# A hybrid decoder step on one core: operands of three stage joints loaded and split at other places, and waits per bank

## The chip, the cores and the metric

The kernel runs on 1 core of one Trainium2 chip. The time is the device time of one execution in microseconds, as a median over runs.

## The reference, cut to what matters

One layer of a decoder, for a prompt of 2048 tokens and 8 sequences of 4 new tokens (2080 columns together), D_MODEL 1024, D_FF 3072:

```python
h = rmsnorm(x, p['g_mix'])
z = h @ p['w_in']
xa, ga, q, k, v = jnp.split(z, [...], axis=-1)
ya = rg_lru(causal_dwconv(xa_ext, ...), ...) * jax.nn.gelu(ga)
yb = attend(partial_rope(q), partial_rope(k), v)     # three dilated patterns, combined
x = x + jnp.concatenate([ya, yb], axis=-1) @ p['w_out']
h = rmsnorm(x, p['g_ffn'])
uf = h @ p['w_ffn_gate']
uc = causal_dwconv(uf_ext, p['conv_f_w'], p['conv_f_b'])
x = x + (jax.nn.gelu(uc) * (h @ p['w_ffn_up'])) @ p['w_ffn_down']
```

and a last RMSNorm. All data are float32.

## The kernel before

**Stages.** Tokens lie along the free axis, channels on the 128 partitions. Phase A computes `w_in`, the RG-LRU and the rotation in five chunks of 416 tokens; attention follows in 48 blocks (`BLOCKS`, order 0, 1, 2 for the three dilations, `cur.idx` 0 to 47); then the output projection, five chunks `c` of eight weight tiles `d` (`t = 8 * c + d`); then gate and up; then down in five chunks. Each float32 operand is split into a high part (`ScalarE` copy to fp32r) and a low part (`VectorE` subtraction), and each product is three matmuls: hi by hi, hi by lo, lo by hi. So for every operand ScalarE makes `*_hi`, VectorE waits for it and makes `*_lo`, and TensorE waits for that.

**Output projection.** For each chunk SP loads `ya` and `yb` of the chunk (`load_y`: chunk 0 to `x1[0]`, the others to `y_in`), ScalarE and VectorE split it (`split_y`, eight pieces `k`, ahead of the loop for chunk 0, in tiles 5 to 7 of the chunk before for the others). A weight tile goes through `stage` (four buffers, `load_tile`), `split_hi` and `split_lo` (three tiles ahead) and takes 24 matmuls of 416 columns into bank `t % 4`. VectorE drains it into `x1` (`evacuated`), ScalarE squares it, VectorE adds the squares up, TensorE sums them over partitions with a matrix of ones (`mean_square_c`), and in the next chunk `root`, `rstd_of` and `normed` turn `x1` into `h`, which `store_h` writes to DRAM from ScalarE's queue. A chunk of `x1` is written over again two chunks later, when its `h` is stored (`h_stored`).

**Gate and up.** The tokens are taken in three pairs of 2 x 348 (`PAIR_AT`, pair 2 overlaps pair 1), and for each of `FT` = 24 feature tiles the 2 x 2 block product of (gate, up) with (first half, second half) by seven products instead of eight: a macro `m`, 72 in all. The moving operands are B11, B21, B22 (parts of `hp`, the loaded pair of `h`) and T1 to T4 (`sum_t`: sums of them); the weights are halves of the gate and up tiles and their sums (`sum_s`). Product `k` of a macro has 12 matmuls of 348 columns and takes moving operand `MOVING[k]`; products 2 and 5 of a macro lag into the next. Products add into three banks A, B, X of the macro's parity; between them ScalarE copies a bank out (`copy_p1`, `copy_p5`, `copy_u2`, to `p1s`, `p5s`, `u2s`) so that the next product may add to it. VectorE adds copies and banks to the four quadrants (`c11`, `c12`, `c22`, product 2 for the fourth), ScalarE and VectorE run the convolution taps and the gelu. GpSimd copies convolution halos (`halo`, `keep`). The copies `p1s` of macro 0 lie in memory that holds chunk 3 of `x1`, so `copy_p1(0)` waits for `h_stored` of chunk 3; `gx` and `gs` lie where the last squares were, so `halo(0)` and `c11(0)` wait for the last mean square (`fms_ready`).

**Order.** Every engine runs one list, written out by hand in the loops over `i` (macro) and `k` (product step) below, and waits in that order. SP's queue issues nearly all loads in one order too: a wait in front of one load holds all behind it. `split_moving` splits an operand for a pair; `HANDOVER` places the seven splits around the macro where a pair begins, at (macro offset, step), and `FIRST` places those of the first pair that are not done in the last chunk of the projection. `EV_DOWN` is the count of `evacuated` of a bank when the projection is over.

## Time and profile before

| | |
|---|---|
| time, median of 3 runs | 2750.04 us (2747.08 to 2751.41) |
| the profiled execution's own time | 2747.07 us |
| its span | 2745.4 us |
| TensorE matmul busy | 2615.8 us (95%), 15584 instructions |
| VectorE busy | 2099.3 us (76%) |
| ScalarE busy | 1519.9 us (55%) |
| GpSimd busy | 477.0 us (17%) |
| granted TensorE clock, mean | 0.977 of full speed |

Busy shares are of the span and hide where the gaps lie. Matmuls are pipelined, so that busy time counts overlap once and an engine that is busy all the time may still run at the lower clock; the number of matmuls in a window tells more. A wait is read from both sides: who was late, and what that engine had stood behind.

### The profile page before, as it was taken

The numbers are of one execution on the slowest core, as the hardware profiler recorded it, in microseconds if no ns is written. First come the engines' busy times: TensorE is split into PE (matmuls) and PEld (weight loads), VectorE is DVE, ScalarE is ACT, GpSimd is POOL, SyncE is SP. The second block draws the span as 40 slices with busy tenths as digits, with TensorE's granted clock in tenths as the row PEclk, the third lists the DMA queues.
The fourth block names the chain that finished last, engine by engine and source line by source line (L and its number), as shares of the span: only waits on it lengthen the run. The fifth ranks groups of instructions, "written<-read, shape, count | busy, mean of one in ns | idle before, by whom it ended". The sixth has DMA issues, their size and how long they took to land.

```text
span 2745.4 us, 44297 instructions
## 1 busy us (share of the span) xinstructions
PE 2615.8 (95%) x15584; PEld 2543.3 (93%) x15584; DVE 2099.3 (76%) x3894; ACT 1519.9 (55%) x2983; POOL 477.0 (17%) x616
## 2 busy tenths in 40 slices
PE   8999999788899989979999999999999899999998
PEld 7899999777789989979999999999999899999997
DVE  7999998688777768799898888888888735455463
ACT  6766776577567744355555555555555524334241
POOL 1343344478313410000000000000000000000000
PEclk9999999889899999989999999999999999999999
DMA  5344344367573458833432243323533365456432
GB/s 179 121 165 162 130 152 152 129 215 243 185 261 115 121 190 291 294 116 135 148 104 96 98 148 110 107 83 104 184 107 109 104 250 190 165 210 219 165 115 96
DMA packets 192440, 430.43 MB, mean 157 GB/s; under 512 B 20980, under 2 KB 117108, under 8 KB 188132
## 3 DMA queue, kind: packets, MB, share of 16 engines
q1 hardware_dynamic: 145312, 367.55, 38.6%
q10 hardware_dynamic: 44676, 51.62, 5.7%
q0 software_dynamic: 2240, 8.52, 0.8%
q8 instruction: 122, 2.00, 0.3%
q14 instruction: 90, 0.74, 0.1%
HBM read 350.47 MB, written 77.17 MB: 156 GB/s over the span
## 4 chain that ended last, share of the span: by engine, by line
PE 75%; DVE 13%; DMA 4%; issue 4%; ACT 2%; POOL 1%; SPq 0%; ACTq 0%; DVEq 0%; POOLq 0%
PE bank L2381 11%; PE bank L2382 11%; PE bank L2383 11%; PE bank L2105 10%; PE bank L2106 10%; PE bank L2107 10%; PE bank L2183 4%; PE bank L2212 2%; PE bank L2195 2%; DVE w_lo L1265 2%; DMA stage<-in_w 1%; DMA qb<-query_rows 1%; PE bank L2211 1%; DVE xT L1273 1%; DVE d L1428 1%
## 5 line engine op out<-in xcount | busy, mean ns | idle before, releaser
L2381 PE MATMUL bank<-b_hi,w_hi 128*128 128x348 f32 x2016 | 653.8, 324 | 33.0 <-ACT u2s L1143 17.4
L2383 PE MATMUL bank<-b_hi,w_lo 128*128 128x348 f32 x2016 | 651.0, 323 | 0.0
L2382 PE MATMUL bank<-b_lo,w_hi 128*128 128x348 f32 x2016 | 650.6, 323 | 0.0
L2381 PEld LDWEIGHTS bank<-b_hi,w_hi 128*128 128x128 f32 x2016 | 381.8, 189 | 36.0 <-issue 31.6
L2382 PEld LDWEIGHTS bank<-b_lo,w_hi 128*128 128x128 f32 x2016 | 381.5, 189 | 0.2 <-issue 0.2
L2383 PEld LDWEIGHTS bank<-b_hi,w_lo 128*128 128x128 f32 x2016 | 381.0, 189 | 0.0
L2105 PE MATMUL bank<-ff_hi,w_hi 128*128 128x416 f32 x960 | 340.4, 355 | 7.2 <-DVE ff_lo L1818 7.2
L2106 PE MATMUL bank<-ff_lo,w_hi 128*128 128x416 f32 x960 | 337.2, 351 | 0.0
L2107 PE MATMUL bank<-ff_hi,w_lo 128*128 128x416 f32 x960 | 335.4, 349 | 0.0
L1174 ACT ACTIVATE w_hi<-stage 128x1024 fp32r<-128x1024 f32 x120 | 126.9, 1058 | 338.1 <-PE bank L2107 308.4
L2105 PE MATMUL bank<-h_hi,w_hi 128*128 128x416 f32 x800 | 286.5, 358 | 19.1 <-DVE h_lo L1278 19.1
L1823 DVE TENSOR_TENSOR w_lo<-stage,w_hi 128x1024 fp32r<-128x1024 f32 x120 | 146.9, 1225 | 202.8 <-ACT w_hi L1174 202.7
L2107 PE MATMUL bank<-h_hi,w_lo 128*128 128x416 f32 x800 | 284.2, 355 | 0.0
L2106 PE MATMUL bank<-h_lo,w_hi 128*128 128x416 f32 x800 | 281.5, 352 | 0.0
L1057 ACT ACTIVATE w_hi<-s_sum 128x512 fp32r<-128x512 f32 x288 | 181.0, 630 | 176.6 <-PE bank L2383 168.9
L1673 DVE TENSOR_TENSOR w_lo<-s_sum,w_hi 128x512 fp32r<-128x512 f32 x288 | 197.7, 688 | 47.6 <-ACT w_hi L1057 39.1
L1057 ACT ACTIVATE w_hi<-stage 128x512 fp32r<-128x512 f32 x216 | 136.2, 632 | 167.8 <-PE bank L2383 164.2
L1265 DVE TENSOR_TENSOR w_lo<-stage,w_hi 128x1024 fp32r<-128x1024 f32 x140 | 191.6, 1368 | 37.1 <-ACT w_hi L713 36.6
L897 ACT ACTIVATE pm<-pm,st 128x256 f32<-128x256 f32 (+1 forms) x384 | 173.0, 451 | 61.6 <-DVE st L1448 52.4
L1448 DVE CUSTOM_DVE_ANT_0 pm<-bank,band 128x256 f32<-128x256 f32 (+1 forms) x384 | 124.5, 362 | 89.9 <-PE bank L2183 89.1
L2105 PEld LDWEIGHTS bank<-ff_hi,w_hi 128*128 128x128 f32 x960 | 180.4, 188 | 10.6 <-issue 8.5
L2107 PEld LDWEIGHTS bank<-ff_hi,w_lo 128*128 128x128 f32 x960 | 180.7, 188 | 2.8
(281 smaller groups left out, 5439.0 us busy)
## 6 DMA issues: line engine op xcount, KB each, us to landing
stage<-in_w SPq DMA_DIRECT2D x404, 512.0 KB, 3.3
past<-in_past SPq DMA_DIRECT2D x32, 1152.0 KB, 6.9
ff_in<-gated_rows SPq DMA_DIRECT2D x15, 1664.0 KB, 10.0
gated_rows<-ucb SPq DMA_DIRECT2D x72, 174.0 KB, 1.9
vb<-out_v SPq DMA_DIRECT2D x48, 256.0 KB, 3.0
attention_rows<-ob SPq DMA_DIRECT2D x32, 264.0 KB, 2.1
oc<-attention_rows SPq DMA_DIRECT2D x16, 528.0 KB, 3.9
hp<-normed_rows SPq DMA_DIRECT2D x3, 2784.0 KB, 12.5
```

Of the source, the lines that this page charges most:

```text
L897: ins = e.activation(v, v, ACT.Exp, bias=st[:, b.n, 0, 2 * t + hd:2 * t + hd + 1], scale=-1.0, accum_out=st[:, b.n, 1, 2 * t + hd:2 * t + ...
L1057: e.activation(half(w_hi, q), raw_weight(i, k), ACT.Copy).then_inc(hi_ready, 1)
L1174: e.activation(w_hi[s][:], stage[s][:], ACT.Copy).then_inc(hi_ready, 1)
L1265: e.tensor_tensor(w_lo[s][:], stage[s % STAGE][:], w_hi[s][:].bitcast(F32), ALU.subtract).then_inc(lo_ready, 1)
L1673: e.tensor_tensor(half(w_lo, q), raw_weight(i, k), half(w_hi, q).bitcast(F32), ALU.subtract).then_inc(lo_ready, 1)
L1823: e.tensor_tensor(w_lo[s][:], stage[s][:], w_hi[s][:].bitcast(F32), ALU.subtract).then_inc(lo_ready, 1)
L2105: e.matmul(out, w_hi[s][:, k], hi, start=start, stop=False)
L2106: e.matmul(out, w_hi[s][:, k], lo, start=False, stop=False)
L2107: return e.matmul(out, w_lo[s][:, k], hi, start=False, stop=stop)
L2381: e.matmul(out, hi, b_hi[j][:, kb], start=begins and kb == 0, stop=False, skip_group_check=True)
L2382: e.matmul(out, hi, b_lo[j][:, kb], start=False, stop=False, skip_group_check=True)
L2383: last = e.matmul(out, lo, b_hi[j][:, kb], start=False, stop=kb == KH - 1, skip_group_check=True)
```

## The change

It does the following.

- **Chunk 0 of the projection.** It is loaded to a buffer of its own (`y_first`, where `hp` will be) from ScalarE's queue at block 42, and split in blocks 46 and 47, one piece in each of the four steps of a block. `y_in` for the other chunks moves to where the `t_sum` will be.
- **First pair of `h`.** `load_pair` moves from SP's queue to GpSimd's. The load for pair 0 waits for the split of chunk 0 and for the stored `h` of chunks 0 and 1; it was behind the split of the last chunk.
- **Last chunk of the projection.** The splits of B11, B21, T1 and T2 are in tiles 1, 3, 5, 6 (`EARLY`; B11, B21, T1 in 5, 6, 7 and T2 in macro 0 before), the sums 0, 1, 2 of `sum_t` in tiles 0, 4, 7 (`EARLY_SUM`; 0 and 1 in tiles 6 and 7 and 2 in macro 0 before), both behind the drain of the tile on VectorE. `normed` runs two pieces a tile over tiles 3 to 6, as in the other chunks (four a tile before), and `store_h(3)` is in tile 7 instead of 5.
- **Side tables.** `cf` and `sf` are loaded behind the first four weight tiles of gate and up, not behind two.
- **Waits per bank.** The first product into each of the banks 0 to 3 in macros 0 and 1 waits for the drain of that bank; before, product 0 waited for all four. The wait for `o_out` is gone.
- **Last mean square.** It is behind product 4 of macro 0 on TensorE, not behind product 1.
- **Bank copies first.** In every macro `copy_p1`, `copy_p5` and `copy_u2` stand in front of the weight split of their step on ScalarE, and `gelu_first` moves from step 4 to step 5, behind `copy_u2`.

```diff
+BANK = (0, 1, 0, 2, 0, 2, 0)
-FIRST = {(0, 0): T2, (0, 3): T3, (0, 4): T4, (0, 6): B22}
+FIRST = {(0, 3): T3, (0, 4): T4, (0, 6): B22}
+EARLY = {1: B11, 3: B21, 5: T1, 6: T2}
+EARLY_SUM = {0: 0, 4: 1, 7: 2}
...
-        y_in = place("y_in", at_hp, [P, KD, C])
+        y_first, y_in = place("y_first", at_hp, [P, KD, C]), place("y_in", at_sums, [P, KD, C])
@@ SP @@
-            load_y(0, x1[0])
...
-                if t == CHUNKS * W_OUT - 2:
-                    e.wait_ge(ml_ready, y_split(CHUNKS - 1, KD - 1))
-                    load_pair(0)
...
             for m in range(2):
                 load_gate(m)
                 load_up(m)
-                if m == 0:
-                    e.wait_ge(h_stored, 16 * (CHUNKS - 1))
-                    e.dma_start(cf[:], a["conv_f"]).then_inc(cf_loaded, 16)
-                    e.dma_start(sf[:], a["state_f"]).then_inc(cf_loaded, 16)
+            e.wait_ge(h_stored, 16 * (CHUNKS - 1))
+            e.dma_start(cf[:], a["conv_f"]).then_inc(cf_loaded, 16)
+            e.dma_start(sf[:], a["state_f"]).then_inc(cf_loaded, 16)
@@ ScalarE, attention @@
+                    if cur.idx >= 46:
+                        if (cur.idx, t) == (46, 0):
+                            e.wait_ge(y_loaded, 32)
+                            e.wait_ge(q_copied, 48)
+                        split_y(0, 4 * (cur.idx - 46) + t)
...
+                if cur.idx == 42:
+                    for s in range(2):
+                        e.wait_ge(ya_stored[s], 16 * 2 * CHUNKS)
+                        e.wait_ge(yt_stored[s], 32)
+                    e.wait_ge(smp_stored, 16)
+                    e.wait_ge(past_used, 32)
+                    e.dma_start(y_first[:, 0:JT], a["ya"][:, :, cols(0)]).then_inc(y_loaded, 16)
+                    e.dma_start(y_first[:, JT:], a["yb"][:, :, cols(0)]).then_inc(y_loaded, 16)
@@ ScalarE, projection @@
-                if c and d == (7 if c + 1 < CHUNKS else 5):
+                if c and d == 7:
                     store_h(c - 1)
-                if c == CHUNKS - 1 and d in (5, 6, 7):
+                if c == CHUNKS - 1 and d in EARLY:
                     e.wait_ge(tile_done, N_OUT + W_OUT * (CHUNKS - 1))
-                    split_moving(0, {5: B11, 6: B21, 7: T1}[d], 0)
+                    split_moving(0, EARLY[d], 0)
@@ ScalarE, gate and up @@
                 for k in range(7):
+                    if k == 1 and i < MACROS:
+                        copy_p1(i)
+                    if k == 4 and i < MACROS:
+                        copy_p5(i)
+                    if k == 5 and i < MACROS:
+                        copy_u2(i)
                     if has_product(i, k) and number_of(i, k) + HI_AHEAD < PRODUCTS:
                         split_weight(number_of(i, k) + HI_AHEAD)
                     if k == 1 and 0 <= i - 2:
                         gelu_second(i - 2)
-                    if k == 1 and i < MACROS:
-                        copy_p1(i)
-                    if k == 4 and i < MACROS:
-                        copy_p5(i)
                     if k == 2 and i < MACROS:
                         tap0_first(i)
-                    if k == 4 and i < MACROS:
+                    if k == 5 and i < MACROS:
                         gelu_first(i)
-                    if k == 5 and i < MACROS:
-                        copy_u2(i)
@@ VectorE, attention @@
+                    if cur.idx >= 46:
+                        if (cur.idx, t) == (46, 0):
+                            e.wait_ge(q_copied, 48)
+                        if (cur.idx, t) == (47, 0):
+                            e.wait_ge(qk_done, 4 * 48)
+                            e.wait_ge(k_stored, 16 * CHUNKS)
+                        split_y(0, 4 * (cur.idx - 46) + t)
@@ VectorE, projection @@
-                    for j in ((), (), (0,), (1,))[t % W_OUT - 4]:
-                        sum_t(0, j)
-                per = 2 if c + 1 < CHUNKS else 4
+                per = 2
-                if c == CHUNKS - 1 and d in (5, 6, 7):
-                    split_moving(0, {5: B11, 6: B21, 7: T1}[d])
...
                 e.tensor_tensor(x1[c % 2][:, d], bank[t % 4][:, 0:C], xs[t % 2][:], ALU.add).then_inc(evacuated[t % 4], 1)
+                if c == CHUNKS - 1:
+                    if d in EARLY_SUM:
+                        sum_t(0, EARLY_SUM[d])
+                    if d in EARLY:
+                        split_moving(0, EARLY[d])
@@ VectorE, gate and up @@
-                    if i == 0 and k in (1, 2):
-                        sum_t(0, k + 1)
+                    if (i, k) == (0, 1):
+                        sum_t(0, 3)
@@ GpSimd @@
+            e.wait_ge(ml_ready, y_split(0, KD - 1))
+            load_pair(0)
...
+                if i % FT == 8 and i < 2 * FT:
+                    p = i // FT
+                    e.wait_ge(ml_ready, b_split(p, B22))
+                    e.wait_ge(summed_t, 4 * p + 4)
+                    load_pair(p + 1)
@@ TensorE @@
-                    if k == 0 and m == 0:
-                        for b in range(4):
-                            e.wait_ge(evacuated[b], EV_DOWN)
-                        e.wait_ge(o_out, 48)
+                    if begins and m < 2 and 3 * u + BANK[k] < 4:
+                        e.wait_ge(evacuated[3 * u + BANK[k]], EV_DOWN)
...
-                    if (i, k) == (0, 1):
+                    if (i, k) == (0, 4):
                         mean_square_c(CHUNKS - 1, ssf)
```

## Rows read from the trace of the kernel before

**Rows 1.** What TensorE waited for, whole span: us in total, times, longest.

```profile
PE bank L2381 <- ACT u2s L1143: 17.4, 5, 5.8
PE bank L2381 <- DVE x L1741: 11.4, 1, 11.4
```

**Rows 2.** Windows: length, busy us (instructions) of each engine, TensorE clock, DMA share, GB/s.

```profile
955.00:964.20 9.20, 9.20 (x70) 8.59 (x69) 7.09 (x26) 7.00 (x23) 4.00 (x11) 1.00 0.39 118
...
1132.40:1168.90 36.50, 36.50 (x192) 35.52 (x190) 24.12 (x33) 11.97 (x17) 0.00 (x0) 1.00 0.80 289
...
1196.48:1202.00 5.52, 5.52 (x21) 5.52 (x22) 5.38 (x7) 3.28 (x4) 0.00 (x0) 0.57 0.00 0
1202.00:1500.00 298.00, 297.97 (x1871) 297.71 (x1870) 265.62 (x520) 173.91 (x337) 21.69 (x88) 1.00 0.35 120
1512.39:1517.00 4.61, 4.61 (x21) 4.61 (x22) 4.61 (x7) 2.42 (x4) 0.77 (x3) 0.69 0.00 0
```

**Rows 3.** Timeline where attention ends: start, us, instruction, [idle before, releaser].

```profile
978.31 3.63 ACT L994 ACTIVATE y_hi<-x 128x416 fp32r<-128x416 f32 x8 [6.71 <-DMA x<-mixed_attention]
...
979.73 0.69 PE L2105 MATMUL bank<-y_hi,w_hi 128*128 128x416 f32 x1 [5.95 <-DVE y_lo L1621]
```

**Rows 4.** Timeline of the projection's last chunk and of macro 0.

```profile
1151.63 1.06 ACT L713 ACTIVATE w_hi<-stage 128x1024 fp32r<-128x1024 f32 x1 [8.53 <-DMA stage<-in_w]
...
1163.42 1.26 ACTq L1010 DMA_DIRECT2D normed_rows<-x  x1
...
1170.84 0.33 SPq L639 DMA_DIRECT2D cf<-in_conv_f  x1
...
1180.34 0.63 PE L2381 MATMUL bank<-b_hi,w_hi 128*128 128x348 f32 x1 [11.41 <-DVE x L1741]
...
1185.96 0.86 PE L2328 MATMUL bank<-ssf,ones 128*128 128x416 f32 x2
...
1189.48 0.64 ACT L1106 ACTIVATE uca<-gx,cf 128x316 f32<-128x316 f32 x1
...
1196.48 0.63 PE L2381 MATMUL bank<-b_hi,w_hi 128*128 128x348 f32 x1 [5.83 <-ACT u2s L1143]
```

**Rows 5.** Timeline where pair 1 takes over.

```profile
1509.63 0.49 ACT L1132 ACTIVATE uca<-uca 128x348 f32<-128x348 f32 x1 [2.56 <-DVE uca L1744]
...
1512.39 0.63 PE L2381 MATMUL bank<-b_hi,w_hi 128*128 128x348 f32 x1 [5.40 <-ACT u2s L1143]
...
1516.69 0.51 DVE L1773 TENSOR_TENSOR upb<-bank,p5s 128x348 f32<-128x348 f32 x1
```

**Rows 6.** VectorE's groups by line, 1132.4 to 1199 us: busy us, mean ns, idle before.

```profile
L1639 DVE TENSOR_TENSOR b_lo<-hp,b_hi 128x1392 fp32r<-128x1392 f32 x4 | 6.4, 1603 | 1.4 <-ACT b_hi L1020 1.4
L1265 DVE TENSOR_TENSOR w_lo<-stage,w_hi 128x1024 fp32r<-128x1024 f32 x5 | 6.1, 1224 | 3.5 <-ACT w_hi L713 3.5
L1741 DVE TENSOR_TENSOR x<-bank,xs 128x416 f32<-128x416 f32 x9 | 5.3, 587 | 7.4 <-DMA xs<-in_x 3.0 <-DMA normed_rows<-x 2.3 <-PE bank L2107 2.2
...
L1634 DVE SCALAR_TENSOR_TENSOR x<-x,gains,rstd 128x416 f32<-128x416 f32 x8 | 4.7, 645 | 0.0
...
L1626 DVE RECIPROCAL rstd<-rstd 128x416 f32<-128x416 f32 x1 | 2.7, 2747 | 0.0
```

**Rows 7.** ScalarE's groups by line, the same stretch.

```profile
L1057 ACT ACTIVATE w_hi<-s_sum 128x512 fp32r<-128x512 f32 x7 | 4.2, 619 | 3.5 <-DVE s_sum L1682 3.5
L1020 ACT ACTIVATE b_hi<-t_sum 128x1392 fp32r<-128x1392 f32 x3 | 4.0, 1347 | 0.0
...
L1143 ACT ACTIVATE u2s<-bank 128x348 f32<-128x348 f32 x1 | 0.4, 442 | 0.0
```

**Rows 8.** DMA issues, whole span: count, KB each, median us to landing.

```profile
hp<-normed_rows SPq DMA_DIRECT2D x3, 2784.0 KB, 12.5
...
xs<-in_x ACTq DMA_DIRECT2D x40, 208.0 KB, 3.6
...
mixed_lru<-d POOLq DMA_DIRECT2D x20, 208.0 KB, 3.0
```

More of the change, by code:

```diff
@@ L574, in _, with load_y @@
             attention_loads()
+            def load_y(c):
+                e.dma_start(y_in[:, 0:JT], a["ya"][:, :, cols(c)]).then_inc(y_loaded, 16)
+                e.dma_start(y_in[:, JT:], a["yb"][:, :, cols(c)]).then_inc(y_loaded, 16)
             e.wait_ge(k_stored, 16 * CHUNKS)
-            for s in range(2):
-                e.wait_ge(ya_stored[s], 16 * 2 * CHUNKS)
-                e.wait_ge(yt_stored[s], 32)
-            def load_y(c, to):
-                e.dma_start(to[:, 0:JT], a["ya"][:, :, cols(c)]).then_inc(y_loaded, 16)
-                e.dma_start(to[:, JT:], a["yb"][:, :, cols(c)]).then_inc(y_loaded, 16)
-            def load_pair(p):
-                e.wait_ge(h_stored, 16 * (2 if p == 0 else CHUNKS))
-                e.dma_start(hp[:], a["h"][:, :, PAIR_AT[p]:PAIR_AT[p] + 2 * HALF]).then_inc(hp_loaded, 16)
-            e.wait_ge(q_copied, 48)
-            e.wait_ge(smp_stored, 16)
-            load_y(0, x1[0])
             e.wait_ge(qk_done, 4 * 48)
@@ L596, in _ @@
             e.wait_ge(c_free, 1)
-            load_y(1, y_in)
+            load_y(1)
             for t in range(W_OUT, CHUNKS * W_OUT):
-                if t == CHUNKS * W_OUT - 2:
-                    e.wait_ge(ml_ready, y_split(CHUNKS - 1, KD - 1))
-                    load_pair(0)
                 load_tile(N_OUT + t, t % STAGE, T_OUT + t % W_OUT)
@@ L604, in _ @@
                     e.wait_ge(ml_ready, y_split(t // W_OUT, KD - 1))
-                    load_y(t // W_OUT + 1, y_in)
+                    load_y(t // W_OUT + 1)
             def load_stage(n, t):
@@ L669, in _ @@
                     load_up(i + 2)
-                if i % FT == 8 and i < 2 * FT:
-                    p = i // FT
-                    e.wait_ge(ml_ready, b_split(p, B22))
-                    e.wait_ge(summed_t, 4 * p + 4)
-                    load_pair(p + 1)
                 if i == 2 * FT + 8:
@@ L922, in combine_exp, with split_y @@
                 e.activation(ce[:], ce[:], ACT.Exp, scale=-1.0).then_inc(cm_exp, 1)
+            def split_y(c, k):
+                e.activation(y_hi[c % 2][:, k], (y_in if c else y_first)[:, k], ACT.Copy).then_inc(mh_ready, 1)
             def body(cur, nxt):
@@ L990, in _ @@
             attention(body)
-            def split_y(c, k):
-                e.activation(y_hi[c % 2][:, k], (y_in if c else x1[0])[:, k], ACT.Copy).then_inc(mh_ready, 1)
             def load_x(t):
@@ L1072, in _ @@
             e.wait_ge(tile_done, N_A)
-            e.wait_ge(y_loaded, 32)
-            for k in range(KD):
-                split_y(0, k)
             for t in range(CHUNKS * W_OUT):
@@ L1572, in copy_out, with split_y @@
                 e.tensor_copy(ob[b.n % 2][:, 0:D_ATT], bank[out_bank(b)][:]).then_inc(o_out, 1)
+            def split_y(c, k):
+                e.wait_ge(mh_ready, y_split(c, k))
+                e.tensor_tensor(y_lo[c % 2][:, k], (y_in if c else y_first)[:, k], y_hi[c % 2][:, k].bitcast(F32),
+                                ALU.subtract).then_inc(ml_ready, 1)
             def body(cur, nxt):
@@ L1615, in _ @@
             combine_max(15, 3)
-            def split_y(c, k):
-                e.wait_ge(mh_ready, y_split(c, k))
-                e.tensor_tensor(y_lo[c % 2][:, k], (y_in if c else x1[0])[:, k], y_hi[c % 2][:, k].bitcast(F32),
-                                ALU.subtract).then_inc(ml_ready, 1)
             def rstd_of(q):
@@ L1704, in _ @@
             e.wait_ge(tile_done, N_A)
-            for k in range(KD):
-                split_y(0, k)
             for t in range(CHUNKS * W_OUT):
@@ L2063, in _, with load_pair @@
             e.sem_inc(c_free, 1)
+            def load_pair(p):
+                e.wait_ge(h_stored, 16 * (2 if p == 0 else CHUNKS))
+                e.dma_start(hp[:], a["h"][:, :, PAIR_AT[p]:PAIR_AT[p] + 2 * HALF]).then_inc(hp_loaded, 16)
+            e.wait_ge(ml_ready, y_split(0, KD - 1))
+            load_pair(0)
             def halo(m):
@@ L2353, in _ @@
                     p, u = m // FT, m % 2
-                    A, B, X = (bank[3 * u + j][:, 0:HALF] for j in range(3))
-                    out = (A, B, A, X, A, X, A)[k]
+                    out = bank[3 * u + BANK[k]][:, 0:HALF]
                     j = MOVING[k]
+                    begins = k in (0, 1, 3)
                     e.wait_ge(lo_ready, N_GU + q + 1)
                     e.wait_ge(ml_ready, b_split(p, j))
-                    if k == 0 and m == 0:
-                        for b in range(4):
-                            e.wait_ge(evacuated[b], EV_DOWN)
-                        e.wait_ge(o_out, 48)
+                    if begins and m < 2 and 3 * u + BANK[k] < 4:
+                        e.wait_ge(evacuated[3 * u + BANK[k]], EV_DOWN)
                     if k == 0 and m >= 2:
```

1 line of the change is left out of this document (removed).

## The prediction, made before the changed kernel was run

> **What bounds the kernel now.** The page's busy shares come first: TensorE is busy for 95% of the span, so only its gaps can give time back. The chain view then names what ended them, and the list of what TensorE waited for prices them: 11.4 us once behind the sum that drains the last bank of the output projection, 17.4 us in five waits behind `u2s` [rows 1]. The windows show the cost next to a full machine: between 1202 and 1500 us TensorE runs 1871 matmuls in 298.0 us, 6.28 per us, with VectorE busy for 265.6 us of them (89%) [rows 2]. Behind a long gap it also runs slower: 21 matmuls in 5.52 us at a granted clock of 0.57 from 1196.48, and 21 in 4.61 us at 0.69 from 1512.39. Those would take 3.3 us at full rate, so such a start costs 2.2 and 1.3 us [rows 2]. Last, the timelines of the four joints show why each gap is there.
>
> **Joint 1, attention to output projection.** The first matmul of the projection starts at 979.73 after 5.95 idle us. The eight pieces of `y_hi` began at 978.31, after ScalarE had waited 6.71 us for chunk 0 to land [rows 3]. The change loads chunk 0 at block 42, some 30 us before its use (a block of attention takes 9.2 us), and splits it in blocks 46 and 47. It removes the gap of 6.0 us and the slow start (1.4 us, an estimate from the two starts priced above), 7.4 us together. It adds four `y_hi` (3.63 us / 8 = 0.45 us each [rows 3]) and four `y_lo` (at most a sum of the same shape, 0.59 us [rows 6]) to each of two blocks, and two DMA issues to ScalarE's queue in block 42. ScalarE is busy for 7.00 of 9.2 us in such a block and goes to 8.8. VectorE is at 7.09 and goes to about 9.2 [rows 2], before any wait of its own; in this place it stands behind ScalarE, which stands behind GpSimd's combination. Block 47 has three mask steps fewer, so VectorE catches up. I put the slip of TensorE at 1 us, with 0 and 5 as bounds (all hidden; all four `y_lo` of both blocks exposed). Gain 6.3 us. Tile 8 waits for the split of chunk 1, which depends on stores that follow TensorE; its wait stays.
>
> **Joint 2, output projection to gate and up.** Take S as TensorE's start of the last chunk: the projection ends at 1180.34 - 11.41 = 1168.93 [rows 4], eight tiles take 36.5 us [rows 2], so S = 1132.4. Before, one load of 2784 KB from SP's queue stood ahead of the weight tiles: ScalarE sat for 8.53 us on a tile until 1151.63, and VectorE never caught up [rows 4]. Product 0 asked for all four banks and so for the very last sum. Product 6 then waited until 1196.48, S + 64.1, for `u2s` [rows 4].
>
> Now VectorE in the last chunk: five full weight splits (1.22 us), six half ones (half of that and a bit, 0.68), eight drains (0.587) and as many sums of squares of the same shape, one reciprocal (2.75), eight `normed` (0.645), four `b_lo` (1.60) and three `t_sum` of the same shape, three `s_sum` shaped like a half split [rows 6]: 6.1 + 4.1 + 9.4 + 2.7 + 5.2 + 6.4 + 4.8 + 2.0 = 40.7 us of busy time against 36.5. Consecutive ones overlap by near 0.1 us, about 37 for the lot, but the first drain waits some 5 us for a store. Laid out tile by tile I get the last drain at S + 39.5, 3 us after TensorE's end. With a wait per bank that costs nothing: product 0 needs only the drain of tile 4 of the chunk (S + 25), products 1 and 3 those of tiles 5 and 6 (S + 31, S + 36).
>
> What is late next is `copy_p1(0)`, now first in ScalarE's queue and bound to the store of chunk 3. That store moves from tile 5 to tile 7: its issue comes after the drain of tile 6, S + 36.5, and it lands 7.4 us later (issued at 1163.42; SP's queue, held for it, moved on at 1170.84 [rows 4]); with the copy (0.44 us [rows 7]) S + 45.3. Three products of 12 matmuls end at S + 42.2, so product 4 waits 3.1 us. Behind it now stands the mean square (it was behind product 1), and `halo(0)`, `c11(0)` and ScalarE's first tap wait for that. From the mean square at 1185.96 to the tap at 1189.48 took 3.5 us, with a late copy between; without it 2.3. Then ScalarE does in order: tap 0.64, weight half 0.62, T3 1.35, copy 0.44, weight half 0.62, T4 1.35, copy_u2 0.44 [rows 4, 7], 5.5 us, less 0.7 of overlap. T3's low half on VectorE (1.60) lies beside it. So product 6 starts at 45.3 + 1.9 + 2.3 + 4.8 = S + 54.3, and a half-speed stretch as before adds 1 us to what it already had: S + 55.3. Gain 64.1 - 55.3 = 8.8, of which I keep 8. Bounds: 3 us (store lands 5 us later) and 12 us (VectorE never late, no first wait). The load of the cf and sf tables behind all four weight loads costs nothing: it lands before the mean square.
>
> The 2784 KB load goes to GpSimd's queue, from when chunk 1 is stored. That store goes out at the end of chunk 2, S - 36.5, and takes 7.4 us, so the load starts 29 us ahead of S. Such a load takes 12.5 us in the median [rows 8]; the traffic falls on an otherwise half free stretch; weight tiles have two or three tiles of slack (9 to 14 us). I price this at nothing, with 3 us as the bound: if the tiles come late, drains slip. GpSimd's issues go with transfers of 208 KB that land in 3.0 us, beside 3.6 us for the same size from ScalarE's queue, with VectorE at work beside both [rows 8]: its queue is no slower. The Trainium skill ("DMA: Bandwidth & Descriptors", § SWDGE vs HWDGE vs iDMA) says GpSimd's transfers need rings that it writes in SBUF, out of which VectorE can lock it while in a 2-port mode. By that rule the load would come late, which is rival E.
>
> **Joints 3 and 4, between pairs.** At 1512.39 TensorE had waited 5.40 us for `u2s`. ScalarE had stood for 2.56 us at the gelu, ahead of T1's split and the copy [rows 5]. With the gelu behind the copy, `u2s` can come at T1 (1.35) + 0.44 us after product 4, near 1508.8, 3.6 us sooner. But VectorE is then the limit: `upb` for the third product on came only at 1516.69 [rows 5], and I see about 1 us of its idle time ahead of that go away. Between 1.0 and 3.6 I take 1.5, plus 1.3 us of slow clock, as the gap is short now: 2.8 us, twice, 5.5 us. Bounds 2 and 12.
>
> **Everything else at nothing.** The bank copies each move ahead of one weight half (0.62 us) in macros in which TensorE never waits; ScalarE splits seven products ahead, so the weight is early by over 10 us. If that cover were gone each of 72 macros would pay up to 0.4 us (rival D). The BANK table names the same banks.
>
> **The sum.** 6.3 + 8 + 5.5 = 19.8 us, off 2747.07 us, the profiled execution's own time (span 2745.4): 2727.3. The median of the runs shown is 3.0 us above that execution, so 2730.
>
> **Rivals.**
> A. Nothing slips and both pair joints lose their gap and slow start: 7.4 + 12 + 12 = 31, 2719. For it: the waits for `u2s` have ScalarE's order as their visible cause. Against: VectorE is at 89% and gets no less work.
> B. The gain of joint 2 turns into the new chain: store 5 us late, VectorE bound at the pairs. 5 + 3 + 2 = 10, 2740. For it: VectorE's sum exceeds TensorE's.
> C. The split in attention doesn't do what it says: VectorE, at 9.2 of 9.2 us, pushes the last blocks out by what it saves. 0.5 + 8 + 5.5 = 14, 2736.
> D. Slower: copies first delay weights where VectorE is the tight engine, a price per macro. 0.44 us (one copy) in each of 72 macros is 32 us, and 32 - 20 = 12 slower, 2762. It decides from 20 / 72 = 0.28 us per macro. Against: not one wait for a weight in the long windows.
> E. The pair's load comes late from GpSimd's queue. VectorE needs it at S + 5. So it can land 34 us after its earliest issue, where such a load takes 12.5, before anything waits; each further us delays the first sum and T1 by one, and 20 more make it even: about 2750. For it stands no row of this kernel.
>
> **How the numbers follow.** Forecast 0.54, A 0.14, B 0.14, C 0.08, D 0.05, E 0.05. The likeliest case alone spans 2722 to 2738. The range 2716 to 2742 takes in A, B and C and leaves out D, E and the tails, under 2 in 10. A measurement of this kernel tells no less than 0.2% (5.5 us) from no change. Faster by more: all of the first four but the far ends, 0.87; within it 0.07 (E, tail of B); slower 0.06 (D, tail of E).
>
> **What would show it.** First projection matmul within 1.5 us of attention's last, with clock 1.0. A wait of about 3 us at product 4 of macro 0 behind the copy, and one near 7 us at product 6 behind `u2s`. Waits for `u2s` at the pairs of 1 to 2 us, waits for `upb` or `c22` in their place. The projection to gate/up distance 9 us shorter. The prediction is wrong if TensorE waits for `pm` or `pt` in blocks 46 and 47 for over 3 us, if waits for `w_lo` appear between the joints, or if the store of chunk 3 lands later than 10 us.

## The result, and the profile after

The changed kernel takes 2743.41 us in the median of 12 runs (2737.94 to 2752.19), the kernel before 2749.62 us beside it (12 runs, 2747.08 to 2751.69). The ratio is 0.9979, with a 95% interval of 0.997 to 0.9988: 6.2 us faster where 20 were forecast, and outside the range. Both profiled executions can be laid beside each other at fixed instructions. The span falls by only 3.5 us (2745.4 to 2741.9), but 2.7 us of that comparison lie in phase A and the first 32 blocks of attention, which the change doesn't touch: block 32 began at 831.46 before and at 834.20 after, and between 826.3 and 837.2 in all 14 profiled executions of this study. Another 0.9 us are lost from the last macro on (587.0 us to the end before, 587.8 after), where nothing was changed. So stretches are compared here, not ends:

| stretch (from and to its first matmuls) | before | after | gain | forecast |
|---|---|---|---|---|
| block 46 to the projection's chunk 2 (joint 1) | 99.92 | 101.64 | -1.7 | 6.3 |
| the last chunk, S, to macro 2 (joint 2) | 82.46 | 75.21 | 7.3 | 8 |
| macros 22 to 26 (joint 3) | 64.04 | 64.00 | 0.0 | 2.8 |
| macros 46 to 50 (joint 4) | 63.57 | 61.98 | 1.6 | 2.7 |

These are single profiles, so it matters how well a stretch repeats where the code is the same. From block 46 to the first projection matmul it is 21.6 us in the changed kernel and in four more profiles (experiments 4 to 7 below). The last chunk to macro 2 takes 75.4 to 78.8 us in eight more (1 to 4, 7 and 9 to 11): the changed kernel's 75.2 is the best of nine, and the gain there is 3.7 to 7.3 us.

First what TensorE waited for in the changed kernel, whole span, to be read against [rows 1]. The 11.4 us behind the last sum are gone, those for `u2s` fell from 17.4 to 12.7, those for `upb` grew from 2.9 to 6.7, and the wait for `p1s` is new.

```profile
PE bank L2390 <- ACT u2s L1137: 12.7, 5, 6.2
...
PE bank L2390 <- DVE upb L1773: 6.7, 5, 1.9
...
PE bank L2390 <- ACT p1s L1146: 4.5, 1, 4.5
```

Then windows of the changed kernel, columns as in [rows 2]: blocks 46 and 47 up to attention's end, the three us after it, the last chunk, and the two pair joints.

```profile
960.68:982.07 21.39, 15.69 (x111) 13.91 (x111) 14.38 (x43) 12.38 (x39) 7.84 (x22) 0.94 0.35 106
982.25:985.25 3.00, 3.00 (x11) 2.87 (x11) 2.94 (x5) 0.00 (x0) 1.05 (x1) 0.50 0.00 0
...
1136.24:1172.66 36.42, 36.42 (x192) 35.76 (x191) 31.03 (x40) 16.08 (x22) 0.00 (x0) 1.00 0.68 225
1479.19:1543.19 64.00, 57.56 (x338) 56.54 (x337) 55.78 (x93) 37.99 (x65) 2.96 (x11) 0.95 0.27 89
1810.93:1872.91 61.98, 56.03 (x338) 55.01 (x337) 54.35 (x86) 36.81 (x62) 1.82 (x6) 0.97 0.28 92
```

The same 111 matmuls of blocks 46 and 47 took 15.4 us before (957.94 to 973.35). Here they take 21.4, so the gap of 5.95 us at [rows 3] has moved into attention, and the slow start is still there (clock 0.50). Next the timeline of block 47 in the changed kernel (start, length, engine, idle before and releaser).

```profile
970.00 1.49 POOL L2016 TENSOR_TENSOR ob<-ob,oc 128x512 f32<-128x512 f32 x1 [3.42 <-DVE ob L1477]
...
970.97 0.97 DVE L1571 TENSOR_TENSOR y_lo<-y_first,y_hi 128x416 fp32r<-128x416 f32 x1
971.87 0.68 DVE L1566 COPY ob<-bank 128x512 f32<-128x512 f32 x1
...
972.69 0.41 PE L2223 MATMUL bank<-vb,pt 128*128 128x64 f32 x2 [1.52 <-DVE ob L1566]
...
974.54 0.17 DVE L1468 TENSOR_TENSOR cm<-cm,st 128x8 f32<-128x8 f32 x1
974.94 0.36 POOL L2000 TENSOR_TENSOR ce<-oc,cm 128x8 f32<-128x8 f32 x2 [3.45 <-DVE cm L1468]
...
975.49 0.22 ACT L905 ACTIVATE ce<-ce 128x24 f32<-128x24 f32 x1 [3.31 <-POOL ce L2000]
975.62 0.53 ACT L909 ACTIVATE y_hi<-y_first 128x416 fp32r<-128x416 f32 x1
...
976.28 0.59 DVE L1571 TENSOR_TENSOR y_lo<-y_first,y_hi 128x416 fp32r<-128x416 f32 x1 [1.57 <-ACT y_hi L909]
...
979.27 0.59 DVE L1571 TENSOR_TENSOR y_lo<-y_first,y_hi 128x416 fp32r<-128x416 f32 x1 [1.83 <-ACT y_hi L909]
...
980.52 0.69 PE L2223 MATMUL bank<-vb,pt 128*128 128x64 f32 x2 [1.75 <-DVE pt L1453]
```

A ring runs through three engines once per block: VectorE's `cm`, GpSimd's differences, ScalarE's exponential, GpSimd's weights, VectorE's reciprocal. ScalarE stood 3.31 us for its turn and `y_hi` stood behind it, so VectorE stood 1.57 us for `y_hi`; 3 us later it stood 1.83 us for the next one, which ScalarE had behind `yt` and the issue of its store. The next copies of `pt` were queued behind both. The waits of VectorE for `y_hi` from 955 to 985 us add up to 6.6, in four. In the 21.4 us it worked for 14.4 and waited for 7.0; in the 15.4 us before it had worked for 10.7.

Joint 2 in the changed kernel, the timeline that answers to [rows 4].

```profile
1107.92 0.95 POOL L2067 DMA_DIRECT2D hp<-normed_rows  x1 [115.23 <-DMA normed_rows<-x]
...
1147.26 0.59 DVE L1736 TENSOR_TENSOR x<-bank,xs 128x416 f32<-128x416 f32 x1 [4.95 <-DMA normed_rows<-x]
...
1177.22 0.54 ACTq L1007 DMA_DIRECT2D normed_rows<-x  x1
...
1183.38 0.46 ACT L1146 ACTIVATE p1s<-bank 128x348 f32<-128x348 f32 x1 [0.80 <-DMA normed_rows<-x]
...
1183.98 0.40 PE L2390 MATMUL bank<-b_hi,w_hi 128*128 128x348 f32 x1 [4.50 <-ACT p1s L1146]
...
1194.00 0.44 ACT L1137 ACTIVATE u2s<-bank 128x348 f32<-128x348 f32 x1
1194.46 1.28 ACT L1126 ACT_TABLE_LOAD   x1
...
1194.59 0.63 PE L2390 MATMUL bank<-b_hi,w_hi 128*128 128x348 f32 x1 [6.20 <-ACT u2s L1137]
```

Macro 0 begins at 1173.23 without a wait. With S = 1136.24, the chunk's first matmul, the late copy is at S + 47 and product 6 at S + 58.4. By the same mark S was 1131.78 before, and product 6 at S + 64.7: 6.4 us were won up to it, and 0.9 between it and macro 2. The pair's load goes out at S - 28 and nothing waits for it.

Pair 1's takeover in the changed kernel, against [rows 5]: every wait of TensorE.

```profile
1506.02 0.40 PE L2390 MATMUL bank<-b_hi,w_hi 128*128 128x348 f32 x1 [1.81 <-ACT u2s L1137]
1513.86 0.40 PE L2390 MATMUL bank<-b_hi,w_hi 128*128 128x348 f32 x1 [1.86 <-DVE upb L1773]
1524.10 0.40 PE L2390 MATMUL bank<-b_hi,w_hi 128*128 128x348 f32 x1 [0.83 <-ACT u2s L1137]
1532.02 0.40 PE L2390 MATMUL bank<-b_hi,w_hi 128*128 128x348 f32 x1 [1.94 <-DVE upb L1773]
```

Before, the wait of 5.40 us was also one of four in these macros (the others 1.21 for `w_lo`, 1.04 for `upb`, 0.63 for `u2s`), 8.3 us together. Now they add up to 6.4, yet the stretch is as long as it was.

### The profile page after: what moved, and what is told of

The parts are those of the page before. It is cut to its first block, busy times and chain, and to the rows that moved or that the text cites. A ratio compares the mean times of both kernels' runs of the same rounds, so it can differ in the third digit from the quotient of the medians.

```text
span 2741.9 us, 44298 instructions
## 1 busy us (share of the span) xinstructions
PE 2620.7 (96%) x15584; PEld 2546.6 (93%) x15584; DVE 2101.8 (77%) x3894; ACT 1519.7 (55%) x2983; POOL 476.1 (17%) x619
## 4 chain that ended last, share of the span: by engine, by line
PE 74%; DVE 14%; DMA 4%; issue 4%; ACT 2%; POOL 1%; SPq 0%; ACTq 0%; DVEq 0%; POOLq 0%
PE bank L2390 11%; PE bank L2391 11%; PE bank L2392 11%; PE bank L2117 10%; PE bank L2118 10%; PE bank L2119 10%; PE bank L2195 4%; PE bank L2224 2%; PE bank L2207 2%; DVE w_lo L1259 2%; PE bank L2223 1%; DVE xT L1267 1%; DVE d L1422 1%; DMA normed_rows<-x 1%; DMA rope<-in_rope 1%
## 5 line engine op out<-in xcount | busy, mean ns | idle before, releaser
L2390 PE MATMUL bank<-b_hi,w_hi 128*128 128x348 f32 x2016 | 653.1, 324 | 24.0 <-ACT u2s L1137 12.7
L880 ACT ACTIVATE pm<-pm,st 128x256 f32<-128x256 f32 (+1 forms) x384 | 173.0, 452 | 63.5 <-DVE st L1442 54.9
L2117 PEld LDWEIGHTS bank<-ff_hi,w_hi 128*128 128x128 f32 x960 | 180.5, 188 | 10.7 <-issue 8.5
L2118 PEld LDWEIGHTS bank<-ff_lo,w_hi 128*128 128x128 f32 x960 | 181.2, 189 | 1.5 <-issue 0.6
## 6 DMA issues: line engine op xcount, KB each, us to landing
hp<-normed_rows POOLq DMA_DIRECT2D x3, 2784.0 KB, 14.3
```

The source lines that it names most:

```text
L880: ins = e.activation(v, v, ACT.Exp, bias=st[:, b.n, 0, 2 * t + hd:2 * t + hd + 1], scale=-1.0, accum_out=st[:, b.n, 1, 2 * t + hd:2 * t + ...
L2117: e.matmul(out, w_hi[s][:, k], hi, start=start, stop=False)
L2118: e.matmul(out, w_hi[s][:, k], lo, start=False, stop=False)
L2390: e.matmul(out, hi, b_hi[j][:, kb], start=begins and kb == 0, stop=False, skip_group_check=True)
```

## The experiments

All edits but the last are made to the changed kernel; "timed" is the median of the runs beside the kernel before on the same chip, with the ratio to it and its interval. The first four ran beside a before of 2750.46 us, the next four beside 2749.52, then three beside 2748.67. The intervals leave some 4 us of doubt on the difference of two such ratios, so what differs by less is read from the profiles.

**1. All splits of chunk 0 behind attention, the load kept early.**

```
-  (both bodies) if cur.idx >= 46: ... split_y(0, 4 * (cur.idx - 46) + t)
+  (ScalarE and VectorE, behind e.wait_ge(tile_done, N_A))
+            for k in range(KD):
+                split_y(0, k)
```

> The changed kernel, with chunk 0 still loaded at block 42, but all eight y_hi and y_lo made behind attention. Theory 1 (the splits inside blocks 46 and 47 cost TensorE what they save; only the wait for the load was worth removing): blocks 46 and 47 take 15.4 us again as in the kernel before, the first projection matmul comes 1.0 to 1.5 us behind attention's last, and the kernel is 5 us faster than the changed one, about 11 us or 0.4% faster than before. Rival (the early load itself, its two issues in ScalarE's queue or its traffic, delays attention): blocks 42 to 47 stay late by several us, and the kernel is no faster than the changed one.

Timed 2741.41 us, 0.9972 (0.996 to 0.9983). Its blocks 46 and 47:

```profile
959.64:974.65 15.01, 13.99 (x111) 13.18 (x111) 10.34 (x35) 8.73 (x31) 6.71 (x21) 1.00 0.33 107
```

Attention is back to 15.0 us, and TensorE then stands 3.6 us for the first `y_lo`, where I had expected 1.0 to 1.5. From block 46 to the first projection matmul it is 18.9 us, against 21.6 in the changed kernel and 21.8 before. By the profiles the early load is worth 2.9 us there, and the splits inside attention lose 2.7 of them. The median is 2.0 us below the changed kernel's, not the 5 expected, and that is within the doubt.

**2. Only the low halves behind attention** (VectorE's loop moved, ScalarE's left).

> The changed kernel with y_hi in blocks 46 and 47 but y_lo behind attention. Theory 1a (VectorE is what lacks time or waits: its busy 7.1 of 9.2 us plus 2.1 for y_lo plus waits for ScalarE): attention ends about where it did in the kernel before, plus 0 to 1 us, and the gap to the projection is 1 us; 4 to 5 us faster than the changed kernel. Rival 1b (ScalarE's queue is what lacks time: y_hi stands ahead of the exponentials): blocks 46 and 47 still take 19 us or more.

Timed 2741.99 us, 0.998 (0.9967 to 0.9993). Attention's end after 16.5 us, then 2.8 us for `y_lo`: 19.7 us. ScalarE's eight pieces cost 1.5 us inside attention, VectorE's eight with their waits the other 4.9. The gap of 1 us and the gain of 4 to 5 us that I had expected did not come: 2.8 us, and 1.4 by the medians.

**3. The low halves one step late.**

```
-                        split_y(0, 4 * (cur.idx - 46) + t)
+                        if (cur.idx, t) != (46, 0):
+                            split_y(0, 4 * (cur.idx - 46) + t - 1)
...
             e.wait_ge(tile_done, N_A)
+            split_y(0, KD - 1)
```

> The changed kernel with each y_lo one step behind its y_hi (the last one behind attention), so that VectorE never stands waiting for ScalarE's y_hi, while its busy time is the same. Theory 1c (the loss is VectorE's 6.6 us of waiting for y_hi in blocks 46 and 47): the slip of attention falls from 6.0 us to 1 or 2 us. Theory 1d (the loss is busy time, 9.2 of 9.2 us): the slip stays at 4 us or more.

Timed 2736.73 us, 0.9954 (0.9937 to 0.9971; 6 runs). Blocks 46 and 47:

```profile
952.80:970.51 17.71, 15.39 (x111) 14.14 (x111) 14.07 (x43) 12.26 (x39) 7.94 (x22) 0.94 0.35 106
```

No wait for `y_hi` is left, the two blocks take 17.7 us, and the projection's first matmul comes 0.2 us behind attention's last one: 17.9 us. Against the changed kernel that is 3.7 us in the profile. The slip against the kernel before is 2.3 us, near theory 1c's 1 to 2 and not 1d's 4 or more. The median is 6.7 us below the changed kernel's, more than the profile accounts for here.

**4. Low halves of the pairs cut** (leaves out three of the four blocks of each `b_lo` in pairs 1 and 2).

```
+                n = 1 if p else KH
-                e.tensor_tensor(b_lo[j][:], raw_operand(j), ...
+                e.tensor_tensor(b_lo[j][:, 0:n], raw_operand(j)[:, 0:n], ...
```

> The changed kernel, but for pairs 1 and 2 VectorE makes only the first of four blocks of each low half (14 splits of 1.6 us become 0.5 us; the rest of the low halves is left as it was, so this part of the computation is not done). ScalarE's work and order are the same. Theory 2 (the joints between pairs are bound by VectorE's work): both joints lose most of their gaps, 6 to 8 us each with the slow clock, and the kernel is 8 us or more faster than the changed one. Rival (ScalarE's order sets them: u2s behind b_hi): the gaps behind u2s stay, and the gain is under 4 us in both together.

Timed 2724.87 us, 0.9908 (0.9889 to 0.9928; 4 runs), 18.5 us below the changed kernel, as theory 2 had it (8 or more). Its joints stand below, beside those of experiment 7.

**5. ScalarE's old order of copies and gelu** put back, all else changed. **6. The mean square behind product 3** of macro 0, not product 4. **7. High halves of the pairs cut** on ScalarE (three of the four blocks of each `b_hi` left out). **8. Experiments 3 and 6 together**, with the last `t_sum` moved behind `c11(0)`.

```
5  copy_p1, copy_p5 behind split_weight; gelu_first at k == 4, ahead of copy_u2
6 -                    if (i, k) == (0, 4):
6 +                    if (i, k) == (0, 3):
                         mean_square_c(CHUNKS - 1, ssf)
7 +                n = 1 if p else KH
7 -                e.activation(b_hi[j][:], raw_operand(j), ACT.Copy)...
7 +                e.activation(b_hi[j][:, 0:n], raw_operand(j)[:, 0:n], ACT.Copy)...
8 -                    if (i, k) == (0, 1):
8 +                    if (i, k) == (0, 2):   (behind c11(i))
                         sum_t(0, 3)
```

> The changed kernel with ScalarE's old order in gate and up: bank copies behind the weight split of their step, the gelu in step 4. Theory 2 (the joints between pairs are bound by VectorE's work, so ScalarE's order moves only which wait shows): macros 22 to 26 take 64.0 us as in both kernels, macros 46 to 50 go from 62.0 back to 63.6 us, the opening macro is 1 to 2 us later because the gelu's table load stands before copy_u2 again; 2 to 4 us slower than the changed kernel. Rival (copies first is worth what was forecast, 2.8 us a joint, and only something else in the change took it back): both joints get 3 us or more longer.

> The changed kernel with the last mean square behind product 3 of macro 0 instead of behind product 4, where TensorE waits for the copy anyway. Theory 3a (the chain mean square, first sum, tap, T3, T4, copy_u2 is bound by the mean square's place): product 6 starts 3 to 4.4 us sooner. Theory 3b (VectorE is late by itself: sum_t(0, 3) of 1.6 us and four half-size sums stand ahead of c11(0)): product 6 starts 1.1 us sooner, as c11(0) can start at 1187.4 instead of 1188.6.

> The counterpart of the run that cut the low halves: for pairs 1 and 2 ScalarE makes only the first of four blocks of each high half (14 copies of 1.35 us become 0.4 us; the other blocks keep the high halves of pair 0, so the operands of pairs 1 and 2 are not those of the reference), VectorE does all its work in its order. Theory 2 (bound by VectorE's work): the joints keep most of their length, macros 22 to 26 take 61 us or more, and the gain over the changed kernel is 2 to 5 us in both together, from VectorE's 4 us of waits for b_hi at each. Rival (ScalarE's queue binds as well): both joints fall to about 55 us as they did with the low halves cut.

> Both mends together: y_lo one step behind y_hi in blocks 46 and 47, the last mean square behind product 3, and sum_t(0, 3) behind c11(0) on VectorE. If the parts add up: attention and its joint as in the run with y_lo one step late (17.9 us from block 46 to the first projection matmul, 3.7 us less than the changed kernel), and product 6 of macro 0 comes 3 to 4 us sooner behind the projection's end (18 us instead of 21.9); 7 us faster than the changed kernel, about 13 us or 0.5% faster than before. If VectorE's lateness eats the second: 4 to 5 us faster than the changed kernel.

The old order (5) timed 2751.2 us, 1.0004 (0.9995 to 1.0013): all of the gain is gone, some 7 us where I had expected a loss of 2 to 4. From S to macro 2 it takes 81.4 us, and macros 46 to 50 take 63.6. ScalarE there shows why:

```profile
1187.66 0.63 ACT L1054 ACTIVATE w_hi<-s_sum 128x512 fp32r<-128x512 f32 x1 [2.84 <-DVE s_sum L1683]
1188.20 0.44 ACT L1146 ACTIVATE p1s<-bank 128x348 f32<-128x348 f32 x1
```

The copy of bank p1 stands behind a weight half, and that one waits 2.84 us for VectorE's sum; in the changed kernel the copy was waiting for the store instead and the wait for the sum came after it, 1.59 us. Behind that, the table load of 1.28 us and the gelu of 0.49 stand ahead of `u2s` again. TensorE's two waits in macro 0 are both longer than the 4.50 and 6.20 us above:

```profile
1188.79 0.63 PE L2390 MATMUL bank<-b_hi,w_hi 128*128 128x348 f32 x1 [7.07 <-ACT p1s L1146]
1201.72 0.63 PE L2390 MATMUL bank<-b_hi,w_hi 128*128 128x348 f32 x1 [8.01 <-ACT u2s L1137]
```

The earlier mean square (6) timed 2745.08 us, 0.9981 (0.997 to 0.9992): no gain. The wait ahead of product 4 has only another name:

```profile
1185.92 1.31 PE L2340 MATMUL bank<-ssf,ones 128*128 128x416 f32 x2 [3.49 <-DVE ssf L1669]
...
1196.30 0.63 PE L2390 MATMUL bank<-b_hi,w_hi 128*128 128x348 f32 x1 [5.92 <-ACT u2s L1137]
```

Product 4 began 6.65 us behind product 3 in both kernels. Product 6 then came 9.4 us behind product 4 and not 10.6, the 1.1 us of theory 3b, but product 3 had waited 1.6 us for a drain in this profile, and product 6 is at S + 58.9. Experiment 8, timed 2736.9 us, 0.9956 (0.994 to 0.9973), is experiment 3 again, and product 6 comes at S + 59.0; the 3 to 4 us that I had hoped to add there are not to be seen. From block 46 to chunk 2 it takes 94.7 us, experiment 3 98.2 and the changed kernel 101.6.

The pair joints, first with the low halves cut (4), then with the high halves cut (7):

```profile
1482.20:1537.26 55.06, 53.99 (x339) 53.46 (x337) 47.31 (x92) 36.96 (x64) 2.14 (x9) 1.00 0.30 103
1804.99:1859.72 54.73, 54.02 (x339) 53.49 (x337) 46.84 (x86) 36.48 (x62) 1.82 (x6) 1.00 0.30 104
```

```profile
1483.57:1542.89 59.32, 55.55 (x338) 55.03 (x337) 54.69 (x92) 31.29 (x64) 2.14 (x9) 0.97 0.28 96
1810.62:1869.46 58.84, 54.25 (x339) 53.49 (x337) 54.22 (x86) 30.80 (x62) 1.82 (x6) 1.00 0.29 96
```

Some 8 us less of VectorE take 8.9 and 7.3 us off a joint, and TensorE is then full. Some 6 us less of ScalarE take 4.7 and 3.1 off, with VectorE at the same 55 us of work; I had expected no less than 61 us. The changed kernel's own first joint holds 1.5 us of slow clock behind its last wait (below). Without them it is some 7.3 us at either joint, and 3.1. So VectorE is the larger part of the bound but not all: each `b_lo` stands behind its `b_hi`, and what ScalarE gives later VectorE does later. Experiment 7 timed 2739.35 us, 0.9961 (0.9946 to 0.9976).

**9. Joint 1 undone**: load and splits of chunk 0 where they were. **10. `y_hi` ahead of the exponential** and of `y_out` in each step on ScalarE. **11. Experiments 3 and 10 together.**

```
9  (SP)            +  e.wait_ge(q_copied, 48) ... load of y_first, splits as in experiment 1
10 (ScalarE) -+  the block "if cur.idx >= 46: ... split_y" moved up,
                 ahead of "if cur.order == 2 and y >= 1 and t == 0: combine_exp(y - 1)"
```

> The changed kernel with joint 1 as it was: chunk 0 loaded from SP's queue when the last q is copied, all its splits behind attention. It prices joint 1 of the change by itself. Theory (the splits inside attention cost what they save, as the waits of VectorE for y_hi stretch blocks 46 and 47 by 6 us): from block 46 to the first projection matmul 21.8 us as before, against 21.6 in the changed kernel and 18.9 with only the load early; the time is within 2 us of the changed kernel's, near 2743. Rival (joint 1 does save its 6 us and something elsewhere eats it): 5 to 6 us slower than the changed kernel, 2749.

> The changed kernel with one edit on ScalarE: in each step of blocks 46 and 47 the y_hi stands ahead of the combination's exponential (which waits for GpSimd) and of the y_out, not behind them. VectorE's order is untouched and no work is removed. Theory (VectorE stands at the head of its queue for a y_hi that is behind ScalarE's own waits): VectorE's waits for y_hi fall from 6.6 us to under 3, blocks 46 and 47 last 16 to 18 us up to attention's end instead of 21.4, and the kernel is 3 to 5 us faster than the changed one. Rival (VectorE simply has more work than a block is long): the four pieces per block are the same, so 21 us stay and the time does not move.

> Both: y_hi ahead of the exponential on ScalarE, and y_lo one step later on VectorE. Theory: blocks 46 and 47 within 1.5 us of the 15.0 us that they take without any split, the first projection matmul within 0.3 us of attention's last, no slow clock behind it; 2 us less than with y_lo one step late alone: 2735. Rival (e3 has already taken all that waits cost, and the rest is work): 17.7 us and 2737 as there.

Joint 1 undone (9) timed 2743.32 us, 0.9977 (0.9965 to 0.999): the changed kernel's time. That edit as it was made is worth nothing that can be told, and the 6.3 us forecast are beyond the doubt of some 4.

Experiment 10 timed 2743.53 us, 0.9982 (0.997 to 0.9994), and my theory of it failed; the rival (more work than a block is long, 21 us, no gain) came nearer. Its waits of VectorE from 955 to 985 us, the window of blocks 46 and 47, and two rows of its timeline:

```profile
DVE cd L1472 <- POOL cd L2007: 3.5, 3, 1.8
...
DVE y_lo L1571 <- ACT y_hi L909: 1.1, 2, 0.5
```

```profile
963.57:983.51 19.94, 15.53 (x111) 13.91 (x111) 15.92 (x43) 12.35 (x39) 7.49 (x22) 0.95 0.35 105
```

```profile
979.82 1.04 POOL L2012 TENSOR_TENSOR oc<-oc,ce 128x512 f32<-128x512 f32 x1
979.97 1.34 DVE L1571 TENSOR_TENSOR y_lo<-y_first,y_hi 128x416 fp32r<-128x416 f32 x1 [0.54 <-ACT y_hi L909]
```

The waits for `y_hi` fell from 6.6 to 1.1 us, as asked, and the two blocks were still 19.9 us long. VectorE is now busy for 15.9 of them, more than the 15.0 that the blocks take without splits, and waits 3.5 us for the ring, 2.7 of them inside the two blocks. Part of the work is longer than priced: a `y_lo` of 0.54 to 0.59 us takes 1.34 beside GpSimd's product and 0.97 beside its sum. The Trainium skill ("SBUF — State Buffer", § Who interferes with whom) says that a VectorE instruction with two SBUF inputs and a GpSimd instruction that reads SBUF take turns. The trace agrees: `y_lo`, begun 0.15 us after GpSimd's, ends 0.45 us after GpSimd's end.

Experiment 11 took 16.3 us for the blocks, with no slow clock behind them, as its theory had it, and timed 2737.8 us, 0.9963 (0.995 to 0.9977), not to be told from experiment 3. The shorter profile (16.4 against 17.9 us) doesn't come out in the runs.

**12. The new order alone**, on the kernel before.

> The kernel before with one edit: ScalarE's new order in the macros (the copies of banks p1, p5 and u2 ahead of the weight halves, the gelu behind the copy of u2). Nothing else of the change. With the changed kernel in its old order at 2751 us, 1.0004 of before, the question is whether the order alone gives the whole gain. Theory A (order and joint 2's other edits need each other: the order shortens only the chain from product 1's bank to u2s, about 3 us, as the table load of 1.28 us and a gelu of 0.49 leave its path and the copy of p1 no longer stands behind a weight half; the 11.4 us at product 0 stay, but are waited out in series): u2s at macro 0 some 3 us sooner, macros 46 to 50 from 63.6 to 62.0, together 4 to 5 us, 2745. Theory B (order is everything): 6 us or more in macro 0, 2742 to 2743. Theory C (order helps only once product 0 starts early): under 2 us in macro 0, 2747 to 2748.

Timed 2748.64 us beside 2749.89, 0.9993 (0.9982 to 1.0003). From S to macro 2 it takes 79.2 us, 3.3 less than before, as theory A had it. But macros 46 to 50 take 63.5 us, and the time is theory C's (2747 to 2748) rather than A's 2745. Every wait of TensorE in macro 0:

```profile
1185.19 0.63 PE L2381 MATMUL bank<-b_hi,w_hi 128*128 128x348 f32 x1 [10.79 <-DVE x L1741]
1199.51 0.39 PE L2381 MATMUL bank<-b_hi,w_hi 128*128 128x348 f32 x1 [3.60 <-DVE w_lo L1673]
```

The wait for the last sum stays as it was in [rows 4], and a copy that comes sooner meets a late weight half. In the medians the order alone gives 1.2 us, all the rest without it gives -1.7, and both together 6.2. The intervals leave the first anywhere from 0.8 us of loss to 5 of gain. That they need each other is 6.7 us by the medians, with some 4.5 of doubt. In the profile of joint 2 it is 3.3 and 1.0 alone, and 7.3 together; the spread of 3.7 to 7.3 for the same code goes largely with when the store lands for which the first drain waits. It landed at S + 11.0 in the changed kernel, S + 13.4 in the slowest, and S + 11.2 in experiment 5, so a late store doesn't explain its 81.4 us.

## Why the prediction was wrong

The direction was right and the size was not: 19.6 us forecast by medians, 6.2 measured. The three terms miss by 8.0, 3.9 and 0.7 us by the profiles, 12.6 of the 13.4 that the medians miss.

**Joint 1, "the slip of TensorE at 1 us, with 0 and 5 as bounds": the step that failed.** The slip was 6.0 us, beyond the upper bound, with the slow start still behind it. The step had both facts in hand: VectorE "goes to about 9.2" of 9.2 us, "before any wait of its own", and stands behind ScalarE, which stands behind GpSimd. Its own rows make 7.09 + 4 x 0.59 = 9.45, more than the block. It then let block 47's missing mask steps catch up. They did not. In the 15.4 us before VectorE had 10.7 us of work and 4.6 of waits, 3.0 of them for GpSimd. The pieces brought it to 14.4 us of work, and the waits grew to 7.0, 6.6 of them for `y_hi`. The bound of 5 us counted the pieces' own time alone, not the waits that they bring along, nor the turns with GpSimd. That was rival C, "pushes the last blocks out by what it saves", which I gave 8%. It came true in its place, and with it the sign that I had set: TensorE waited 4.2 us for `pm` and `pt` in blocks 46 and 47, where over 3 meant wrong. Experiments 1, 9 and 10 show it, and experiment 3 gets some 4 us back by asking for each `y_hi` a step after it is ordered.

A smaller part: behind the 2.1 us for chunk 1's split the changed kernel ran at a clock of 0.83, the kernel before at 1.00 (below). That is the 1.5 us by which joint 1 came out a loss in the profile.

**Joint 2: the mechanism was right in its order of waits; the term held in the profile, in part by luck.** Product 0 without a wait; product 4 behind the late copy for 4.50 us (3.1 forecast); product 6 behind `u2s` for 6.20 us (near 7); S + 58.4 where S + 55.3 was said. The sum itself had slipped: 36.5 + 7.4 + 0.44 makes S + 44.3 for the late copy and not 45.3, and S + 54.3 for product 6. The chunk takes 0.6 us longer than the 36.5 by which S was placed, so 64.1 was 64.7 and up to product 6 the gain is 6.4 us for 8.8; the 0.9 us behind it and a store that landed early for this code bring the 7.3. The last drain came at S + 44.7, not S + 39.5, and the store went out at S + 41.0, not S + 36.5, but landed 6.1 us later and not 7.4. VectorE had 31.0 us of work in TensorE's 36.4, and stood 4.95 us for the store as laid out; to its last drain it worked for 39.3 us. What the prediction didn't see is that this gain hangs on two gates in series. I named the copy as first in ScalarE's queue, but gave the order no price here; experiment 5 takes only ScalarE's order away and the time is that of before. The place of the mean square, which I named as what stands behind the late copy, is worth 1.2 us behind product 4 and none in the median (6).

**Joints 3 and 4, "I see about 1 us of its idle time ... go away" and 2.8 us each: mis-sized.** The gelu did leave the path, and `u2s` came after 1.81 us of wait and not 5.40. `upb` took its place, as the prediction had warned. But 0.0 us came out at the first joint and 1.6 at the second. Where the code is the same the second takes 62.0 us in the changed kernel and six others, and 63.5 in three more (6, 8 and 12); the first takes 64.0 us in all of these but experiment 11, where it takes 62.5. In every one of them the last wait is for `upb` and ends at the same place, 52.8 us into the first joint or 52.4 into the second. The difference lies behind it, from there to the end of the joint: the changed kernel at both joints, experiment 6 at the second, experiment 11 at the first.

```profile
1532.02:1543.19 11.17, 11.17 (x60) 11.17 (x61) 10.52 (x19) 5.80 (x11) 0.81 (x2) 0.85 0.39 126
1863.28:1872.91 9.63, 9.63 (x61) 9.63 (x61) 9.56 (x18) 4.97 (x10) 0.00 (x0) 1.00 0.46 147
```

```profile
1865.20:1876.37 11.17, 11.17 (x61) 11.17 (x61) 10.51 (x19) 5.80 (x11) 0.81 (x2) 0.85 0.38 127
```

```profile
1523.30:1532.92 9.62, 9.62 (x60) 9.62 (x61) 9.55 (x18) 4.97 (x10) 0.00 (x0) 1.00 0.44 146
```

So the new order makes each joint some 1.6 us shorter, and a slow clock behind the last wait (0.85 over 11.17 us) takes 1.5 of them back. Slow clock ahead of that wait costs nothing: at the first joint the changed kernel has some of it and waits 0.83 us for `u2s` where experiment 6, without it, waits 2.37, and the wait for `upb` ends at the same place. The forecast took the short gap's clock as won. Why the slow clock falls where it does stays open, and where the second joint takes 62.0 us, the end of the kernel takes 0.9 us more (587.8 to 588.0 from macro 71 on, against 586.9 to 587.1 with 63.5).

**At nothing, and rightly:** the copies ahead of the weight halves cost nothing per macro (macros 26 to 46 take 267.7 us in both, rival D), and the load from GpSimd's queue is not waited for (rival E). By the rule of the Trainium skill that the prediction weighed ("DMA: Bandwidth & Descriptors", § SWDGE vs HWDGE vs iDMA), a load from GpSimd's queue can be held up while VectorE is in a 2-port mode; no run shows whether VectorE was in one. Such loads took 14.3 us in the median against 12.5 from SP's queue, and nothing waited.

## What to carry to other kernels

Before work is put into a stretch to fill TensorE's gap, ask what the engine that gets it has left after its waits, not after its busy time; an engine in a ring with two others has less than its busy share shows. Let an engine ask for another's product a step after it was ordered: the same eight pieces, one step later, took 3.7 us off the joint in the profile, and the median fell by 6.7. Where the clock or a wait moves from one place to another, look at what stands behind it: 1.5 us of slow clock ahead of TensorE's last wait for VectorE cost nothing here, and behind it they cost all. And where two gates stand in series, neither edit alone shows its worth: take each out of the finished version as well as putting it alone into the old one. The fastest version that leaves nothing out is experiment 3, 2736.7 us, 13.7 below the kernel before; 8 and 11 can't be told from it.
